# A decoder step's norms: roots kept in PSUM, squares added in pairs on GpSimd, gate residual moved to GpSimd

### Which function is being tuned?

```python
def rmsnorm(x, g):
    y = x * lax.rsqrt(jnp.mean(x * x, axis=-1, keepdims=True) + EPS)
    return y * g

def layer(r, p, ...):
    h = rmsnorm(r, g_mix)
    proj = h @ w_in                      # u | bg | cg | hv
    ...                                  # causal pooling of u, bg * conv3(cg * hv)
    r = r + concat([y_pool, y_conv]) @ w_out
    h2 = rmsnorm(r, g_ffn)
    a, v = split(causal_dwconv(h2 @ w_up))
    r = r + (silu(a) * v) @ w_down
    gate = sigmoid(rmsnorm(r, g_ple) @ w_ple_gate)
    r = r + gate * (p @ w_ple_proj)      # p: per-layer input embeddings
    return r, ...                        # and at the end rmsnorm(r, g_final)
```

### What does the change do?

`Norm` gets `pairs`: with `pairs=3` the squares 0 to 5 are added in pairs on GpSimd and five ones-matmuls are left of eight; this holds for the norms made in both `proj_block` stages and in `gate_block` (15 in all). Ln and Exp work in the held PSUM bank unless `sbuf` is asked for, and the bank is given back after the last apply. The gate's residual goes to GpSimd (VectorE for the last column of the last block), its factor 0.5 into one pass over the embeddings (`p_half`). The Ln table is asked for behind the last tanh, three output DMAs are issued earlier, and the last output goes in pieces of 3, 2, 2 and 1 tiles.

```diff
 class Norm:
     def square(self, k):
         ...
-                self.pend.append((ap, key))
+                if k >= 2 * self.pairs:
+                    self.pend.append((ap, key))
+                elif k % 2 == 0:
+                    self.left = (ap, key)
+                else:
+                    ap0, key0 = self.left
+                    tt(ap0, ap0, ap, ALU.add, r=[key0, key], w=[key0], eng="pool")
+                    self.pend.append((ap0, key0))
     def mm(self, n=1):
         ...
-                    st, sp = self.cnt == 0, self.cnt == 7
+                    st, sp = self.cnt == 0, self.cnt == 7 - self.pairs
...
+            def close(self, func, dst):
                 self.mm(8)
+                assert self.cnt == 8 - self.pairs
+                self.rs, self.rk = dst
+                act(self.rs, PS[:, self.bank, 0:BN[self.b]], func, r=[("ps", self.bank), "EPSV"],
+                    w=[self.rk], bias=EPSV[:, 0:1], scale=1.0 / 1024.0)
...
             def root(self):
+                act(self.rs, self.rs, AF.Exp, r=[self.rk], w=[self.rk], scale=-0.5)
+
+            def finish(self, sbuf=False):
+
+                self.close(AF.Ln, self.in_sbuf() if sbuf else (PS[:, self.bank, 0:BN[self.b]], ("ps", self.bank)))
+                if sbuf:
+                    self.free()
+                self.root()
...
 gate_block:
-            nm = Norm(b, sq_G(GSLOT[b]))
+            nm = Norm(b, sq_G(GSLOT[b]), pairs=3)
             for oc in range(8):
+                final = b == LASTB and oc == 7
...
                 act(scr(T, S), psv(bg, S), AF.Tanh, r=pkeys(bg, S), w=[("scr", T)], scale=0.5)
+                if final:
+                    act(DUMMY[:, 1:2], EPSV[:, 0:1], AF.Ln, r=["EPSV"], w=["DUMMY"])
                 stt(scr(T, S), scr(T, S), 1.0, psv(bp, S), ALU.add, ALU.mult,
                     r=pkeys(bp, S) + [("scr", T)], w=[("scr", T)])
                 run(mids.get(oc, ()))
-                stt(Rb(b, oc), SCR[:, T, 0, 16:16 + n], 0.5, Rb(b, oc), ALU.mult, ALU.add,
-                    r=[rkey(b, oc), ("scr", T)], w=[rkey(b, oc)])
+                tt(Rb(b, oc), SCR[:, T, 0, 16:16 + n], Rb(b, oc), ALU.add,
+                   r=[rkey(b, oc), ("scr", T)], w=[rkey(b, oc)], eng="dve" if final else "pool")
                 if oc:
                     nm.square(oc - 1)
-                if oc >= 4:
+                if oc in (3, 5, 7):
                     nm.mm()
...
+        def p_half(b):
+
+            o = GSLOT[b] * BW
+            v = GB[:, 4:6, o:o + BN[b]]
+            act(v, v, AF.Copy, r=ptk(b), w=ptk(b), scale=0.5)
...
 both proj_block stages:
-                nm = Norm(b, sq_H(b))
+                nm = Norm(b, sq_H(b), pairs=3)
...
+                if bi == len(blks) - 1:
+                    hk.setdefault(4, []).append(lambda: p_half(blks[0]))
...
 the end:
-                act(DUMMY[:, 1:2], EPSV[:, 0:1], AF.Ln, r=["EPSV"], w=["DUMMY"])
                 fin.square(7)
...
-                for q in range(4):
-                    for k in (2 * q, 2 * q + 1):
+                for q, (k0, k1) in enumerate(((0, 3), (3, 5), (5, 7), (7, 8))):
+                    for k in range(k0, k1):
                         apply_y(fin, k)
```

More of the change, by code:

```diff
@@ L352, in build_program, with __init__ @@
         class Norm:
-            def __init__(self, b, sq, alt=(), src=None):
+            def __init__(self, b, sq, alt=(), src=None, pairs=0):
+                self.pairs = pairs
                 self.src = src or (lambda k: (Rb(b, k), rkey(b, k)))
@@ L359, in __init__ @@
                 self.cnt = 0
+                self.left = None
                 self.pend = []
@@ L383, in copy, with in_sbuf, last_use @@
             def copy(self):
+                self.close(AF.Identity, self.in_sbuf())
+                self.free()
+            def close(self, func, dst):
                 self.mm(8)
[L386 to L392, removed]
+                assert self.cnt == 8 - self.pairs
+                self.rs, self.rk = dst
+                act(self.rs, PS[:, self.bank, 0:BN[self.b]], func, r=[("ps", self.bank), "EPSV"],
+                    w=[self.rk], bias=EPSV[:, 0:1], scale=1.0 / 1024.0)
+            def in_sbuf(self):
+                self.slot = next_rs()
+                kept["rs"].add(self.slot)
+                return RS[:, self.slot, 0:BN[self.b]], ("rs", self.slot)
+            def last_use(self):
+                if self.rk[0] == "rs":
+                    kept["rs"].discard(self.slot)
+                else:
+                    self.free()
             def free(self):
@@ L398, in root, with finish_copied @@
             def root(self):
[L399 to L414, removed]
+                act(self.rs, self.rs, AF.Exp, r=[self.rk], w=[self.rk], scale=-0.5)
+            def finish(self, sbuf=False):
+                self.close(AF.Ln, self.in_sbuf() if sbuf else (PS[:, self.bank, 0:BN[self.b]], ("ps", self.bank)))
+                if sbuf:
+                    self.free()
+                self.root()
+            def finish_copied(self):
+                act(self.rs, self.rs, AF.Ln, r=[self.rk], w=[self.rk])
+                self.root()
         def sq_H(b):
@@ L429, in apply_h @@
             b = nm.b
-            n = BN[b]
             x, xk = nm.src(k)
-            stt(Hb(b, k), x, vcol(gcol + k), RS[:, nm.rs, 0:n], ALU.mult, ALU.mult,
-                r=[xk, ("rs", nm.rs), "VEC"], w=[("H", k, HSLOT[b])])
+            stt(Hb(b, k), x, vcol(gcol + k), nm.rs, ALU.mult, ALU.mult,
+                r=[xk, nm.rk, "VEC"], w=[("H", k, HSLOT[b])])
             if k == 7:
-                kept["rs"].discard(nm.rs)
+                nm.last_use()
         def apply_y(nm, k):
             b = nm.b
-            n = BN[b]
-            stt(Rb(b, k), Rb(b, k), vcol(GFIN + k), RS[:, nm.rs, 0:n], ALU.mult, ALU.mult,
-                r=[rkey(b, k), ("rs", nm.rs), "VEC"], w=[rkey(b, k)])
+            stt(Rb(b, k), Rb(b, k), vcol(GFIN + k), nm.rs, ALU.mult, ALU.mult,
+                r=[rkey(b, k), nm.rk, "VEC"], w=[rkey(b, k)])
             if k == 7:
-                kept["rs"].discard(nm.rs)
+                nm.last_use()
         def y_out(b):
@@ L913, in build_program @@
                     hk[1] = [lambda: n3.mm(4)] + [lambda k=k: n3.square(k) for k in range(4, 8)]
-                    hk[2] = [n3.finish]
+                    hk[2] = [lambda: n3.finish(True)]
                 if t == 1 and pi == 0:
@@ L940, in build_program, with out_dma @@
                 prev = nm
+            if lastt:
+                def out_dma(dst, src, r):
+                    P.dma("sp", "semO", (lambda e: e.dma_start(out=dst, in_=src)), r=r)
+                out_dma(u_out_d, UOUT[:, :, :], ["UOUT"])
+                out_dma(c_out_d, COUT[:, :, :], ["COUT"])
+                out_dma(f_out_d, FOUT[:, :, :], ["FOUT"])
             gu, pu = [], []
@@ L952, in build_program @@
                 md = {i: [] for i in range(8)}
+                if not lastb:
+                    hk[2] += [lambda b=blks[bi + 1]: p_half(b)]
                 early = ()
@@ L956, in build_program @@
                         n4 = nrm["n1", 4]
-                        early = [pr.finish, lambda: n4.mm(8), n4.finish]
+                        early = [pr.finish, lambda: n4.finish(True)]
                     else:
@@ L991, in build_program @@
                 run(applies(apply_h, n4, GM, range(8)))
-                late = {3: [lambda: fl.mm(8), y0.root, y1.root, fl.finish],
+                late = {3: [lambda: fl.mm(8), y0.finish_copied, y1.finish_copied, lambda: fl.finish(True)],
                         "conv": ys(y0, range(8)) + [lambda: seq_do(lambda: y_out(0), lambda: x_in(4, 9))]}
             else:
-                act(DUMMY[:, 1:2], EPSV[:, 0:1], AF.Ln, r=["EPSV"], w=["DUMMY"])
                 fin.square(7)
[L998 to L1002, removed]
                 fin.finish()
-                for q in range(4):
-                    for k in (2 * q, 2 * q + 1):
+                b = fin.b
+                for q, (k0, k1) in enumerate(((0, 3), (3, 5), (5, 7), (7, 8))):
+                    for k in range(k0, k1):
                         apply_y(fin, k)
[L1007 to L1010, removed]
+                    P.dma("sp", "semYL%d" % q, (lambda e, k0=k0, k1=k1: e.dma_start(
+                        out=yT[b, :, k0:k1, :], in_=R[:, RSLOT[b], k0:k1, :])),
+                        r=[rkey(b, k) for k in range(k0, k1)])
         assert ust["next"] == nunits
```

### What did one profiled run look like?

One profiled execution on the slowest core, in us unless ns is written; L12 is line 12 of the kernel. 1 busy time (PEld: TensorE's weight loads), 2 busy tenths in 40 slices (PEclk: granted clock), 3 DMA queues, 4 the chain that ended last, 5 costly groups with the idle time before them and its releaser, 6 DMA issues.

```text
span 850.1 us, 13284 instructions; the slowest of 8 cores (847.9 to 850.1 us)
## 1 busy us (share of the span) xinstructions
PE 807.1 (95%) x4180; PEld 788.4 (93%) x4180; DVE 564.9 (66%) x850; ACT 350.6 (41%) x569; POOL 231.9 (27%) x329
## 2 busy tenths in 40 slices
PE   4799999999999999999999999979999999999993
PEld 3699899999999999999999999979999999999993
DVE  3469636777664775577654867764786876677476
ACT  2422333555302452455536645223553152355463
POOL 2110001154411443244402011211255145254200
PEclk9999999999999999999999999989999999999997
DMA  9844620653362325343345228670666956655525
GB/s 266 241 125 124 161 75 1 198 147 101 120 217 92 109 91 152 97 146 103 99 150 154 86 66 269 211 236 26 199 199 199 304 179 167 204 155 194 155 83 185
DMA packets 36019, 129.33 MB, mean 152 GB/s; under 512 B 4208, under 2 KB 6896, under 8 KB 35184
## 3 DMA queue, kind: packets, MB, share of 16 engines
q0 software_dynamic: 30880, 107.26, 41.7%
q1 hardware_dynamic: 5072, 21.22, 7.7%
HBM read 119.44 MB, written 9.88 MB: 152 GB/s over the span
## 4 chain that ended last, share of the span: by engine, by line
PE 85%; DVE 7%; issue 2%; DMA 2%; ACT 2%; DVEq 0%; POOL 0%; ACTq 0%; POOLq 0%
PE PS L317 85%; DVE SCR L175 5%; DMA WS<-wst 2%; ACT SCR L169 1%; DVE R L175 1%; DVE SCR L172 1%; DVE H L175 1%; ACT RS L169 0%; DMA R<-xT 0%; ACT L169 0%; DVE GB L172 0%; DVE GB L175 0%; DVEq L1020 0%; POOL WS L284 0%; ACT GB L169 0%
## 5 line engine op out<-in xcount | busy, mean ns | idle before, releaser
L317 PE MATMUL PS<-H,WS 128*128 128x418 f32 (+5 forms) x2720 | 534.2, 355 | 13.4 <-DVE H L175 6.0
L317 PEld LDWEIGHTS PS<-H,WS 128*128 128x128 f32 x2720 | 514.6, 190 | 24.9 <-issue 17.8
L175 DVE SCALAR_TENSOR_TENSOR SCR<-PS,VEC,SCR 128x832 f32<-128x832 f32 (+3 forms) x288 | 247.4, 873 | 74.4 <-ACT SCR L169 57.5
L317 PE MATMUL PS<-GB,WS 128*128 128x416 f32 (+1 forms) x1280 | 255.6, 351 | 7.2 <-DVE GB L172 4.4
L317 PEld LDWEIGHTS PS<-GB,WS 128*128 128x128 f32 x1280 | 239.7, 189 | 10.8 <-issue 9.3
L284 POOL DMA_DIRECT2D WS<-wst x204 | 111.2, 548 | 281.8 <-PE PS L317 261.7
L169 ACT ACTIVATE SCR<-PS,VEC 128x832 f32<-128x832 f32 (+3 forms) x144 | 125.6, 878 | 115.1 <-PE PS L317 115.1
L172 POOL TENSOR_TENSOR GB<-SCR 128x832 fp32r<-128x832 f32 (+3 forms) x72 | 112.2, 1558 | 206.2 <-DVE SCR L175 198.0
L172 DVE TENSOR_TENSOR R<-PS,R 128x416 f32<-128x416 f32 (+3 forms) x128 | 84.5, 691 | 76.7 <-PE PS L317 76.2
L175 DVE SCALAR_TENSOR_TENSOR H<-R,VEC,RS 128x416 fp32r<-128x416 f32 (+1 forms) x112 | 67.2, 643 | 49.8 <-ACT RS L169 49.8
L169 ACT ACTIVATE H<-R 128x416 fp32r<-128x416 f32 (+1 forms) x96 | 50.0, 549 | 76.3 <-DVE R L172 63.3
(11 more groups left out here) (49 smaller groups left out, 190.9 us busy)
## 6 DMA issues: line engine op xcount, KB each, us to landing
WS<-wst POOLq DMA_DIRECT2D x188, 512.0 KB, 5.3
yT<-R SPq DMA_DIRECT2D x4, 1664.0 KB, 8.6
WS<-wst POOLq DMA_DIRECT2D x16, 384.0 KB, 3.7
R<-xT SPq DMA_DIRECT2D x4, 832.0 KB, 13.0
R<-xT SPq DMA_DIRECT2D x2, 1664.0 KB, 10.6
GB<-pT POOLq DMA_DIRECT2D x5, 416.0 KB, 3.9
R<-xT SPq DMA_DIRECT2D x4, 416.0 KB, 6.2
SCR<-xT SPq DMA_DIRECT2D x1, 1664.0 KB, 13.1
```

Source lines behind the costliest of these rows:

```text
L175: P.op("dve", (lambda e: e.scalar_tensor_tensor(out=out, in0=in0, scalar=scalar, in1=in1, op0=op0, op1=op1)), r=r, w=w)
L317: ins = e.matmul(o, l, m, start=st, stop=sp)
```

### What were the times without the change?

| what | value |
|---|---|
| time, median of 2 runs | 853.45 us (853.06 to 853.85) |
| profiled execution: time, span of its slowest core | 851.62 us, 850.1 us |
| busy PE / DVE / ACT / POOL | 807.1 / 564.9 / 350.6 / 231.9 us |
| share of PE in the chain that ended last | 85% |
| share of DVE, ACT, DMA, issue in it | 7%, 2%, 2%, 2% |
| granted TensorE clock, all cores | 0.983 to 0.988 of full speed |

### What happened to the run time?

Change in run time: +4.3%.

The changed kernel takes 889.6 us (median of 9 runs) against 852.9 us (median of 8 runs of the kernel before beside it): 1.043 times as long, 95% interval 1.0416 to 1.0439, or 36.7 us more. In some executions of these kernels the cores of a die ran at a granted clock of 0.81 to 0.95 and up to 10% longer; the ratios leave the executions counted as slow out.

The account below looks back on a forecast made before the run. TensorE was taken to set the time where the change acts. 853.5 - 8.5 - 2.5 + 16 + 11 + 7 gave 876 us, lowered to 873 us for absorbed stalls; range 850 to 884 us.

Parts of the forecast that it names:

- The three stall terms: TensorE standing behind late pair sums: 16 us at gate pairs, 11 us where table loads delay tanh, 7 us in projection blocks.
- Removed matmuls and end: 45 ones-matmuls fewer in 15 norms, about 8.5 us saved; a shorter end of the kernel, 2.5 us saved.
- Gate stalls: Gate blocks: 1.3 us per pair, 12 pairs, 16 us; about 3.7 us at three places behind table loads, 11 us.
- the second term: End of the kernel: Ln table load, part of VectorE's backlog and of the last store leave the chain, 2.5 us saved.
- Projection stalls: Projection blocks with an earlier norm to apply: TensorE waits about 1.2 us for a pair sum in each of six, 7 us.
- Some of these stalls will be absorbed: Across all predicted stalls: some will not show, so 873 us was forecast instead of the sum of 876.
- A root in PSUM and the halved embeddings touch little: Norm roots kept in PSUM and the pass halving the embeddings: little effect on the path, no time put in the sum.

### Why was the prediction right on the side and short on the size?

I forecast 873 us (850 to 884), slower, from removed matmuls, a shorter end and stalls of TensorE behind pair sums. The kernel took 889.6 us for 852.9 before: the side and its mechanism were right, the size lies outside the range.

**The main cause, shown:** TensorE works through its queue in order, and the change puts ones-matmuls where their pair sum is not ready; TensorE then stood 26.3 us in the gate blocks and 9.3 us in the projections. With only the pairs taken out the kernel took 857.2 us, 32.4 less; with all work left where the change puts it and only the ones-matmuls moved later, 859.3 us, 30.3 less. So it is not GpSimd's added work by itself, but the place at which TensorE asks for its sums. Why the sums are late in the gate blocks: for the greater part because they stand on GpSimd behind the residual of the next column. With the two exchanged and nothing else changed the gate waits fell from 26.3 to 10.3 us; with the residual back on VectorE they fell to 7.8 us, and the kernel took 874.2.

**The step that failed: a wait was priced at its own length.** The three stall terms, 16, 11 and 7 us, are 34 us of standing, and the trace has 35.6 us. But the sum put at nothing what a wait costs beyond its length, and took 3 us off besides. The runs show a restart of about 0.25 us behind each of 36 waits (9 us by an estimate) and a lowered clock behind the three long ones (granted 0.50 to 0.67, 5.5 us), and only about 1.4 us that was absorbed. Term by term:

**Removed matmuls and end (8.5 and 2.5 us):** 45 matmuls at 0.19 us are gone, and the end from the last gate matmuls was 13.1 us, for 15.6 before. Both terms held in size. I credited the end to the Ln table, VectorE's backlog and a smaller last piece. The table load and the pieces alone do not give it: with all squares summed singly the end was 12.8 us, and with the roots also back in SBUF it was 16.1 us, though the table load and the pieces were those of the change. So it was in part luck that the second term came out.

**Gate stalls (16 and 11 us of waiting):** the chain of tanh, product, residual and sum against TensorE's pace gave 1.3 us for each usual pair and about 3.7 us in three places behind table loads. The trace has 15.9 us in 12 waits and 10.4 us in the three (3.08, 3.08 and 4.25). The waiting held; its consequences were missing. After each of the three long waits TensorE ran at a granted clock of 0.50 to 0.67: ten matmuls took 3.40 us instead of 1.86 in the last, 18 took 5.77 and 4.97 us instead of about 3.40 and 3.35 in the others, together 5.5 us. And a wait costs more than its figure: in the last column two embedding matmuls started 2.00 us ahead of the ones-matmul, against 0.36 before, which is 1.64 us for a wait labelled 1.47, and the next matmul follows a late one after 0.27 us instead of 0.19. That is about 0.25 us for each of the 36 waits, 9 us by this estimate.

**Projection stalls (7 us), the term that was furthest off:** I took one pair's lateness, 1.2 us, as the price of a block with an earlier norm to apply, for six blocks. Such a block has up to three waits (0.28, 0.72 and 0.23 us in one, up to 1.32 for a single one in another), 1.1 to 1.7 us together; that one pair's 1.2 us came near this sum was luck. Each of the four blocks without an earlier norm has one wait of about 0.2 us. Together they are 21 waits, 9.3 us, and with 0.25 us of restart for each 14.6 us, twice the term.

**"Some of these stalls will be absorbed" (3 us taken off):** about half of that was. The kernel before waited 1.38 us for an apply at the start of its last gate block, and in the changed kernel that wait does not show: TensorE there comes from a pair-sum wait of 1.44 us. 35.6 us of waits, 9 of restarts and 5.5 of clock, less 8.5 and 2.4, make 39 us. The stages grew by 38; the spans differ by 36.3, because the first output projection started 1.5 us earlier on that core. The agreement is that of an estimate: the last pair sum's wait of 1.47 us is in the sum and also in the end's 13.1 us, and a new wait of 1.50 us in the second tile's first up units is not in it.

**"A root in PSUM and the halved embeddings touch little":** with no pairs this was wrong for both, and the two hide each other: the root in PSUM saves time, the halving costs it. There, writing the roots to SBUF again cost 5.4 us (862.6 for 857.2), mostly because VectorE's applies then meet GpSimd's residuals: two applies took 2.01 us instead of 1.18, the residual 1.27 instead of 1.07, and TensorE's wait for the last of the applies was 6.57 us instead of 2.33. The Trainium skill, SBUF — State Buffer, section "Who interferes with whom", says that a VectorE instruction with two SBUF inputs contends with a GpSimd instruction that reads SBUF, and that one with at most one does not, outside VectorE's two-port modes; these rows agree. Leaving the halving out gave 4.6 us (858.0 for 862.6): in the second tile ScalarE, in order too, stood 3.3 us for the transfer of the next block's embeddings, and every later tanh behind it. So with the pairs out the rest of the change left the kernel at 857.2 us, some 4 us above the kernel before instead of 2.5 below. In the changed kernel itself less of this reaches TensorE: ScalarE's wait for the transfer is 1.01 us, while TensorE stands for a pair sum anyway, and the wait in the up units is 1.50 us. What the two cost under the pair stalls was not tried.

### What carries over to other kernels?

A matmul saved is worth its slot (0.19 us here), a matmul whose input is late costs the wait, a restart (about 0.25 us here), and behind some waits of 1.9 us and more the clock; so before moving a producer to a slower engine, add up its chain against the number of matmuls that stand ahead of its consumer, and move the consumer back along with it. Look at what stands ahead of the producer in its own queue as well: exchanging two lines on GpSimd gave back 16 us of waits without taking away any work. A pass that waits for a transfer does not belong on an engine that feeds the critical one in order.

### What did the runs show of the hardware that was not expected?

- Behind waits of 3.1 to 4.3 us the granted clock was 0.50 to 0.67 in the next 3.6 to 5.2 us; behind a wait of 1.26 us it stayed at 1.00. In between, the length of a wait did not decide alone: with the residual back on VectorE the clock was 0.57 in the 4 us behind a wait of 1.90 us and 1.00 behind one of 1.99 us, and with the ones-matmuls moved later it was 1.00 behind a wait of 2.38 us and 0.67 behind one of 2.21 us. What decides it stays open.
- VectorE's apply took about 0.59 us beside a GpSimd add when its root was in PSUM (1.18 for two) and about 1.0 us when it was in SBUF (2.01 for two); beside nothing, at the end of the kernel, eight took 4.5 us from either memory.
- A norm bank that holds its root through the applies can hold up the matmul that gets this bank next: 1.50 us in the second tile's first up units of the changed kernel and 1.79 us with no pairs, 0.31 us with the roots back in SBUF, and no such wait in the kernel before.
